# Up projection of the ConvFFN: unsplit fp32 weights as the moving operand, tokens stationary in four 32-column quarters of the array

### Which function is being tuned?

```python
x = x + rmsnorm(mix @ w_out, norm_post_mix)
h2 = rmsnorm(x, norm_pre_ffn)                       # 512 tokens x 1024
up = causal_dwconv(h2 @ w_up, conv_f_w, conv_f_b)   # 1024 -> 5632, 3 taps over tokens
u_gate, u_val = jnp.split(up, 2, axis=-1)
y = jax.nn.gelu(u_gate, approximate=True) * u_val   # 2816 channels
x = x + rmsnorm(y @ w_down, norm_post_ffn)
```

### Which lines change?

The rows of `g_f` stay fp32 and the tiles of up are read from `w_raw` directly. For each k block eight matmuls are issued: four with 32 own tokens (two token groups, two halves of the channels) stationary in one quarter of the array's columns and 256 channels moving, and four with 32 tokens that begin with the halo, 128 channels each. The result lies in the bank as 128 partitions x 384. Two ScalarE copies scale it, and three fp32 transposes with 128x128 operands turn it into the former layout. The rms column is spread to the 128 partitions by eight one-column matmuls. A slot of an up tile is now free when TensorE has done the tile, not when VectorE has split it.

```diff
-            split_hi(TILE["up0a"]) ... split_hi(TILE["up0b"])          # ScalarE
             for b in range(2):
                 act.wait_ge(h2_turned, b + 1)
-                blocks4(bank[2 + b][:, 0:KT * M], g_hi, b).then_inc(h2_hi_ready, 1)
-            for n in range(TILE["up1a"], TILE["up2b"]):
-                split_hi(n)
+                blocks4(bank[2 + b][:, 0:KT * M], g_f, b).then_inc(h2_ready, 1)
...
-                A(u_tm[g % 2][0:M, :], bank[4 + g % 2][0:M, :], ACT.Copy, scale=rs_c[0:M, 2:3]).then_inc(up_read, 1)
+                A(u_own[g % 2][:, :], bank[4 + g % 2][:, 0:HALF // 2], ACT.Copy, scale=rs_q[:, 0:1]).then_inc(up_read, 1)
+                A(u_halo[g % 2][:, :], bank[4 + g % 2][:, HALF // 2:HALF // 4 * 3], ACT.Copy, scale=rs_q[:, 1:2])\
+                    .then_inc(up_read, 1)
...
-                if g < N_UPG - 2:
-                    split_lo(n + 4)                                     # VectorE
...
             def up_turn(g):
-                turn4(bank[6 + g % 2], u_tm[g % 2], 0).then_inc(up_turned, 1)
+                turned = bank[6 + g % 2][:, 0:4 * M].rearrange("p (a b m) -> p a b m", a=2, b=2)
+                MM(bank[6 + g % 2][:, 0:4 * M].rearrange("p (v m) -> p v m", v=4)[:, :, 0:32], u_halo[g % 2][:, :],
+                   ident[:, :].rearrange("p (q m) -> p q m", q=4), start=True, stop=True, is_transpose=True)
+                for v in range(2):
+                    ins = MM(turned[:, :, v, HALO:M], u_own[g % 2][:, P * v:P * v + P],
+                             ident[:, :].rearrange("p (a m) -> p a m", a=2), start=True, stop=True, is_transpose=True)
+                ins.then_inc(up_turned, 1)
+
+            def up_tile(psum, n, k0, first, last):
+                slot = RAW_SLOT[n]
+                pe.wait_ge(w_landed[slot], 16 * RAW_SLOT[:n + 1].count(slot))
+                for k in range(KT):
+                    for q in range(4):
+                        t, c = HALO + 32 * (q % 2), HALF * k + HALF // 2 * (q // 2)
+                        MM(psum[32 * q:32 * q + 32, 0:HALF // 2], g_f[:, k0 + k, t:t + 32],
+                           w_raw[slot][:, c:c + HALF // 2], start=first and k == 0, stop=False, skip_group_check=True)
+                    for q in range(4):
+                        c = HALF * k + HALF // 4 * q
+                        ins = MM(psum[32 * q:32 * q + 32, HALF // 2:HALF // 4 * 3], g_f[:, k0 + k, 0:32],
+                                 w_raw[slot][:, c:c + HALF // 4], start=False, stop=last and k == KT - 1,
+                                 skip_group_check=True)
+                return ins.then_inc(tile_done, 1)
...
-                    half_tile(psum, TILE[f"up{g}" + "ab"[b]], block_of(g_hi), block_of(g_lo), KT * b, b == 0, b == 1)
-                if g:
+                    up_tile(bank[4 + g % 2], TILE[f"up{g}" + "ab"[b]], KT * b, b == 0, b == 1)
+                if g == 0:
+                    ...                                                 # the eight matmuls that spread the rms column
+                else:
                     up_turn(g - 1)
```

More of the change, by code:

```diff
@@ L163, in layer @@
         ffn, ffn_end = over(off_h)
-        g_hi = ffn("g_hi", [P, KD, M], F32R)
-        g_lo = ffn("g_lo", [P, KD, M], F32R)
+        g_f = ffn("g_f", [P, KD, M])
         yf = ffn("yf", [P, KF, OWN])
-        u_tm = [ffn(f"u_tm{s}", [P, HALF]) for s in range(2)]
+        u_own = [ffn(f"u_own{s}", [P, HALF // 2]) for s in range(2)]
+        u_halo = [ffn(f"u_halo{s}", [P, HALF // 4]) for s in range(2)]
+        rs_q = ffn("rs_q", [P, 2])
         u_c = [ffn(f"u_c{s}", [P, 4, OWN]) for s in range(2)]
@@ L365, in layer @@
         h2_turned = sem("h2_turned")
-        h2_hi_ready = sem("h2_hi_ready")
+        rs_spread = sem("rs_spread")
+        rs_q_ready = sem("rs_q_ready")
         h2_ready = sem("h2_ready")
@@ L429, in tile @@
                 m = before(RAW_SLOT, n)
-                if m >= TILE["down0"]:
+                if m >= TILE["up0a"]:
                     sp.wait_ge(tile_done, m + 1)
@@ L811, in rms_halves @@
                 A(r, r, ACT.Exp, scale=-0.5).then_inc(rs, 1)
-            split_hi(TILE["up0a"])
             rms_halves(M, lambda b: bank[b][0:M, :], lambda b: (tile_done, TILE[f"out{b}b"] + 1), 0,
                        out_squared, out_half, out_ln, out_rs)
-            split_hi(TILE["up0b"])
             for b in range(2):
                 act.wait_ge(h2_turned, b + 1)
-                blocks4(bank[2 + b][:, 0:KT * M], g_hi, b).then_inc(h2_hi_ready, 1)
-            for n in range(TILE["up1a"], TILE["up2b"]):
-                split_hi(n)
+                blocks4(bank[2 + b][:, 0:KT * M], g_f, b).then_inc(h2_ready, 1)
             rms_halves(M, lambda b: x1[0:M, HALF * b:HALF * b + HALF], lambda b: (x1_ready, b + 1), 2,
                        x1_squared, x1_half, x1_ln, x1_rs)
+            act.wait_ge(rs_spread, 1)
+            A(rs_q[:, :], bank[2][:, 0:2], ACT.Copy).then_inc(rs_q_ready, 1)
             def gelu(g):
@@ L842, in first_tap @@
                       bias=col(pv, c + FFN_TAPS), scale=col(pv, c + FFN_TAPS - 1)).then_inc(gate_tap2, 1)
-            act.wait_ge(x1_rs, 1)
+            nc.scalar.preload_act_table(ACT.Gelu_apprx_tanh)
+            act.wait_ge(rs_q_ready, 1)
             for g in range(N_UPG):
[L847 to L851, removed]
                 act.wait_ge(tile_done, TILE[f"up{g}b"] + 1)
@@ L855, in _ @@
                     act.wait_ge(up_turned, g - 1)
-                A(u_tm[g % 2][0:M, :], bank[4 + g % 2][0:M, :], ACT.Copy, scale=rs_c[0:M, 2:3]).then_inc(up_read, 1)
+                A(u_own[g % 2][:, :], bank[4 + g % 2][:, 0:HALF // 2], ACT.Copy, scale=rs_q[:, 0:1]).then_inc(up_read, 1)
+                A(u_halo[g % 2][:, :], bank[4 + g % 2][:, HALF // 2:HALF // 4 * 3], ACT.Copy, scale=rs_q[:, 1:2])\
+                    .then_inc(up_read, 1)
                 if g:
                     first_tap(g - 1)
-                if g < N_UPG - 2:
-                    split_hi(n + 5)
                 if g >= 2:
@@ L1186, in _ @@
             split_lo(TILE["out1b"])
-            split_lo(TILE["up0a"])
             dve.wait_ge(x_again, 16)
@@ L1206, in _ @@
                                        in1=h2_tm[0:M, cols], op0=ALU.mult, op1=ALU.add).then_inc(h2_scaled, 1)
[L1207 to L1211, removed]
             for b in range(2):
@@ L1246, in gated @@
                 V.tensor_tensor(yf[:, 2 * g:2 * g + 2, :], uc[:, 0:2, :], uc[:, 2:4, :], ALU.mult).then_inc(y_made, 1)
-            split_lo(TILE["up1b"])
             for g in range(N_UPG):
-                n = TILE[f"up{g}a"]
-                if g < N_UPG - 2:
-                    split_lo(n + 4)
+                taps(g)
                 if g:
[L1254 to L1260, removed]
+                    gated(g - 1)
             gated(N_UPG - 1)
@@ L1543, in up_turn @@
             def up_turn(g):
-                pe.wait_ge(up_read, g + 1)
+                pe.wait_ge(up_read, 2 * g + 2)
                 if g >= 2:
@@ L1549, in up_turn @@
                     pe.wait_ge((r_ready, i_ready)[g], HEADS)
-                turn4(bank[6 + g % 2], u_tm[g % 2], 0).then_inc(up_turned, 1)
+                turned = bank[6 + g % 2][:, 0:4 * M].rearrange("p (a b m) -> p a b m", a=2, b=2)
[19 more added lines that the diff above has]
+                return ins.then_inc(tile_done, 1)
             pe.wait_ge(mix_ready, 2)
             for g in range(N_UPG):
-                psum = bank[4 + g % 2][0:M, :]
                 if g >= 2:
-                    pe.wait_ge(up_read, g - 1)
+                    pe.wait_ge(up_read, 2 * g - 2)
                 for b in range(2):
@@ L1559, in _ @@
                         pe.wait_ge(h2_ready, b + 1)
-                    half_tile(psum, TILE[f"up{g}" + "ab"[b]], block_of(g_hi), block_of(g_lo), KT * b, b == 0, b == 1)
-                if g:
+                    up_tile(bank[4 + g % 2], TILE[f"up{g}" + "ab"[b]], KT * b, b == 0, b == 1)
+                if g == 0:
+                    pe.wait_ge(x1_rs, 1)
+                    for q in range(4):
+                        t = HALO + 32 * (q % 2)
+                        MM(bank[2][32 * q:32 * q + 32, 0:1], ident[0:M, t:t + 32], rs_c[0:M, 2:3], start=True, stop=True)
+                    for q in range(4):
+                        ins = MM(bank[2][32 * q:32 * q + 32, 1:2], ident[0:M, 0:32], rs_c[0:M, 2:3],
+                                 start=True, stop=True)
+                    ins.then_inc(rs_spread, 1)
+                else:
                     up_turn(g - 1)
```

### Where does the old version spend its time?

The page is one execution under the profiler, slowest core; times in us unless marked ns, Lnnn a source line. Parts: engine busy times, 40 slices in busy tenths (PEclk is TensorE's granted clock), DMA queues, the critical chain, the costliest instruction groups (busy, mean ns, idle before and its releaser), DMA issues.

```text
span 386.4 us, 4769 instructions; the slowest of 8 cores (380.6 to 386.4 us)
## 1 busy us (share of the span) xinstructions
PE 365.6 (95%) x1706; PEld 250.9 (65%) x1706; DVE 305.6 (79%) x447; ACT 245.2 (63%) x318; POOL 45.2 (12%) x78
## 2 busy tenths in 40 slices
PE   7999999999999999999999989977999999989994
PEld 4988686867778888768668667633665655545331
DVE  0665987769897805898888988999999999999721
ACT  3465653778775508778777949764567897867311
POOL 1010002040505000501404103110000000000000
PEclk9999999999999999999999999996999999999998
DMA  7993385423536110539259566868499999998961
GB/s 214 322 361 123 123 298 180 165 122 109 219 109 220 60 48 19 215 109 345 91 217 329 173 198 255 327 204 346 142 322 345 349 365 348 354 330 301 303 262 27
DMA packets 13382, 86.46 MB, mean 224 GB/s; under 512 B 1496, under 2 KB 2152, under 8 KB 3375
## 3 DMA queue, kind: packets, MB, share of 16 engines
q1 hardware_dynamic: 12649, 85.63, 63.2%
q10 hardware_dynamic: 710, 0.53, 0.5%
HBM read 85.36 MB, written 0.26 MB: 222 GB/s over the span
## 4 chain that ended last, share of the span: by engine, by line
DVE 48%; PE 37%; issue 7%; ACT 7%; ACTq 1%; POOL 0%; DVEq 0%; POOLq 0%
DVE w_lo L881 24%; PE bank L1318 6%; PE bank L1578 5%; PE bank L1313 5%; PE bank L1314 5%; DVE xc L1016 3%; DVE u_c L1237 3%; ACT w_hi L553 3%; PE bank L1388 3%; PE bank L1392 3%; PE bank L1389 3%; PE bank L1296 3%; DVE l L1040 2%; DVE f_t L996 1%; DVE pq L996 1%
## 5 line engine op out<-in xcount | busy, mean ns | idle before, releaser
L881 DVE TENSOR_TENSOR w_lo<-w_raw,w_hi 128x2048 fp32r<-128x2048 f32 x66 | 149.1, 2282 | 12.6 <-ACT w_hi L553 12.5
L553 ACT ACTIVATE w_hi<-w_raw 128x2048 fp32r<-128x2048 f32 x63 | 118.8, 1908 | 1.3 <-PE bank L1318 1.2
L1313 PE MATMUL bank<-w_hi,h_hi 128*66 128x512 f32 (+1 forms) x144 | 57.8, 401 | 0.0
L1314 PE MATMUL bank<-w_hi,h_lo 128*66 128x512 f32 (+1 forms) x144 | 56.6, 393 | 0.0
L1388 PE MATMUL bank<-h_hi,w_hi 128*128 128x512 f32 x128 | 51.4, 401 | 0.0
L1389 PE MATMUL bank<-h_lo,w_hi 128*128 128x512 f32 x128 | 50.4, 394 | 0.0
L1318 PE MATMUL bank<-w_lo,h_hi 128*66 128x512 f32 (+1 forms) x144 | 39.4, 395 | 1.8 <-DVE w_lo L881 1.8
L1313 PE MATMUL bank<-w_hi,g_hi 128*66 128x512 f32 x88 | 34.8, 396 | 0.3 <-issue 0.3
L1314 PE MATMUL bank<-w_hi,g_lo 128*66 128x512 f32 x88 | 34.6, 393 | 0.0
L1392 PE MATMUL bank<-h_hi,w_lo 128*128 128x512 f32 x128 | 32.4, 395 | 0.0
L1318 PEld LDWEIGHTS bank<-w_lo,h_hi 128*66 128x66 f32 (+1 forms) x144 | 22.6, 159 | 13.4 <-DVE w_lo L881 3.8
(11 more groups left out here) (190 smaller groups left out, 552.7 us busy)
## 6 DMA issues: line engine op xcount, KB each, us to landing
w_raw<-weights_dram SPq DMA_DIRECT2D x77, 1024.0 KB, 7.1
x_in<-x_dram SPq DMA_DIRECT2D x4, 512.0 KB, 11.3
lru_w<-lru_w_dram SPq DMA_DIRECT2D x1, 1024.0 KB, 19.5
v_own<-v_tm ACTq DMA_DIRECT2D x2, 132.0 KB
x<-x_dram SPq DMA_DIRECT2D x1, 264.0 KB
g_post<-gains_dram SPq DMA_DIRECT2D x1, 264.0 KB
g_pref<-gains_dram SPq DMA_DIRECT2D x1, 264.0 KB
valid<-there_dram SPq DMA_DIRECT2D x1, 256.0 KB, 19.5
```

Source lines behind the costliest of these rows:

```text
L553: A(w_hi[PART_SLOT[n]][:, :], w_raw[RAW_SLOT[n]][:, :], ACT.Copy).then_inc(hi_ready, 1)
L881: V.tensor_tensor(w_lo[PART_SLOT[n]][:, :], w_raw[RAW_SLOT[n]][:, :], w_hi[PART_SLOT[n]][:, :].bitcast(F32), ALU.subtract).then_inc(lo_rea ...
L1313: MM(psum, xh, part_of(w_hi, n, k), start=first, stop=False)
L1314: return MM(psum, xl, part_of(w_hi, n, k), start=False, stop=False)
```

### How long did it take before?

| | |
|---|---|
| median of 3 runs | 387.35 us (387.04 to 388.29) |
| profiled execution, time | 388.14 us |
| its span on the slowest core | 386.4 us |
| busy TensorE / VectorE / ScalarE | 365.6 / 305.6 / 245.2 us |
| spans of the eight cores | 380.6 to 386.4 us |

### Did it help?

New time over old: 1.0073, so slower.

| | before | after |
|---|---|---|
| median | 387.88 us (17 runs) | 390.81 us (17 runs) |
| ratio | | 1.0073, 95% interval 1.0053 to 1.0094 |
| span of the slowest core in the profile | 386.4 us (core 3) | 390.1 us (core 4) |
| spans of the eight cores | 380.6 to 386.4 us | 381.3 to 390.1 us |
| up stage on the eight cores | 69.1 us on each | 67.5 to 74.9 us, mean 71.9 |

The kernel is slower by 0.7%. VectorE and ScalarE lost their work as forecast; the time did not follow.

What follows compares the result with a forecast made beforehand. With the splits gone, the weight stream and TensorE's fp32 matmuls bound: up 63 us to near 354, last tile near 371.5, matmuls 1.75 and tail 6 make span 379.5, with waiting and 1 us to time 381.5 us, range 377 to 399.

Steps and rivals of the forecast that it cites:

- VectorE and ScalarE off the path: Up stage: removing the splits means neither bounds any more; VectorE had been busy 10.00 of 10 us.
- A tile of up costs TensorE 2.6 us: Up stage: if four quarters overlap, a k block costs 0.44 us for own columns plus 0.22 us for the halo.
- Its turn: Up stage: the turn of each group, put at about 0.5 us, part of 5.7 us a group.
- Up takes 11 x 5.7 = 63 us and ends near 354: Whole up stage: 11 groups of 5.7 us, turns of about 0.5 us included, where up had run from 291.67 to 360.80.
- Then the stream bounds, with its last tile near 371.5 us: Up's end and down: the weight stream, kept full, sets the pace and lands the last tile near 371.5 us.
- 379.5 had been forecast: Kernel's end: span after the last tile near 371.5, one tile of matmuls (1.75 us) and 6 us behind the last matmul.
- The way to slower, named with 438 us, two quarters at a time: Up: short fp32 passes overlap only two at a time, k block 1.3 us, up 120 us; slower by over 0.3% overall 0.40.
- The milder form, issue of passes and loads at 3.2 us a tile: Up: issuing 64 passes and 64 weight loads a tile costs 3.2 us, giving 392 us; no chance of its own.

### Why was the prediction wrong?

The prediction was 381.5 us with a range of 377 to 399, and faster as the likelier side. The kernel took 390.81 us against 387.88: inside the range, on the other side.

- **VectorE and ScalarE off the path: right.** VectorE fell from about 10 us busy in 10 to between 2 and 4.4.
- **A tile of up costs TensorE 2.6 us, because fp32 passes in four quarters overlap: right.** A k block starts every 0.65 us. Its turn was put at 0.5 us a group; 5.8 us a group less two tiles of 2.6 us leaves 0.6 us.
- **Up takes 11 x 5.7 = 63 us and ends near 354: this is the step that failed.** It took 67.5 to 74.9 us, 73.8 on the slowest core, and ended at 364.4. The sum had TensorE's columns and no term for its instructions. Weight loads and passes, 256 instructions, are used up in 5.6 to 5.8 us, while the block of instructions that follows often needs over 6 us to come through DMA engines full of weights (3.9 us until its packet begins, 1 us for the packet, 1.4 us until TensorE goes on). On the slowest core eight blocks began with a break of 0.35 to 1.95 us. Three runs showed the cause. With seven eighths of the bytes of nearly all up tiles left out and every instruction kept, a group (two tiles and a turn) took 5.81 us while the stream was at 45 GB/s and 6.4 to 6.5 us in the same run as soon as it was back at 333 GB/s; that kernel took 383.5 us. With the stream full and 48 instead of 128 loads and passes a tile, up took 62.9 us on all four cores at full clock. With 96 of them it took 63.3 us on all six cores at full clock, and no break was left. So the main cause of the measured outcome is instruction fetch behind the weight stream: 10.5 us of the 73.8 us on the slowest core.
- **How the 10.5 us divide.** The slowest core, laid pass by pass beside the run with the quiet stream over the first 1250 of its 1455 passes, was 8.7 us behind: 7.1 us came about at the nine starts of instruction blocks and 1.6 us in one stretch where the granted clock was 0.50, the 1.2 GHz level, from 319.0 to 322.4 us. Between the blocks nothing was lost; the rest of the 10.5 us came in the last 205 passes. Over all of up the seven longest breaks exceed the usual 0.2 us between starts by 5.3 us, and what else was lost at the starts of blocks is shorter breaks and quarters out of step, where the timeline shows groups of 2, 3 or 6 passes in place of 8. The half clock followed the longest break (1.95 us, at 317.3 us). It followed a break of 2.50 us on another core as well, and did not on a third whose break was as long, so a break does not always bring it.
- **Then the stream bounds, with its last tile near 371.5 us: not in the changed kernel, but so once the breaks are gone.** In the changed kernel the weights of up lay ready for 10 us and more, and down ran back to back, 19.1 us after up, as before. With three quarters of the instructions, the last tile landed at 370.7 us, TensorE waited for it, and the span of that core was 378.6 us; 379.5 had been forecast. The six cores at full clock ended between 378.0 and 383.0 us, so the slowest of them still missed it by 3.5 us.
- **The way to slower, named with 438 us, two quarters at a time: did not happen.** The milder form, issue of passes and loads at 3.2 us a tile, was priced at 392 us, where its own terms make 394: up 11 x 6.9 = 76 us, then 26 us to the end. It comes near the measured time (up took 71.9 us in the mean, less the turns 3.0 us a tile) by luck: issue itself keeps up, as 5.81 us a group with a quiet stream shows, and it was the supply of instructions that did not.

The balance from the slowest core before to the slowest after: up began 1.1 us earlier (291.7, 290.6) and took 4.7 us longer (69.1, 73.8), down and the tail 0.1 us; 386.4 to 390.1 us. The spread matters too. Up paced by VectorE took 69.1 us on every core; paced by instruction fetch it took 67.5 us on one core and 74.9 on another, and the chip's time is that of the unluckiest.

### What carries over to other kernels?

Count instructions as a rate: loads and passes per microsecond beside a saturated DMA stream are a bound of their own. Here blocks of 256 instructions in 5.6 to 5.8 us starved and blocks in about 7.4 us did not, at 330 to 340 GB/s of weights. When an engine stops inside a run of instructions without waits, and the profile calls it "issue", look whether the breaks lie 256 instructions apart and whether a 16 KB packet of the instruction queue ends just before; then widen the instructions, or thin the stream. Both took the breaks away here. Thinning it left weights out, so it shows the cause and is no change to keep as it stands; widening brought a lower clock on some cores (below).

### What did the runs show of the hardware?

- An instruction packet of 16 KB took about 1 us, where there was a break TensorE went on 1.2 to 1.7 us after its end (1.3 to 1.5 us on core 4), and in the changed kernel the packet began 1.4 to 5.5 us after the start of the block before, over all eight cores (4.8 us on core 4 from 296.62 to 301.43 us), against about 0.5 us when the stream was quiet. Under about 3.4 us fits into a block of 5.8 us, and that is why some blocks began without a break and one core's up took 67.5 us. With 48 loads and passes a tile, 256 instructions last about 14 us, and there the packets began within 2 us beside the same full stream (starts of blocks counted off, not seen as breaks). Why the rate of use matters, and whether a packet waits behind those of all tiles issued or only shares the engines, was not tried.
- In both kernels with the full stream and without breaks (48 and 96 loads and passes a tile), some cores were granted 0.81 of the clock, between the levels of 1.2 and 2.4 GHz, from 4 to 10 us into up until down was over. In the profiled executions these were cores 4 to 7 in one and cores 0 and 1 in the other. By the mean clocks of all 12 executions the cores fell in pairs, 0 with 1, 2 with 3, 4 with 5, 6 with 7, from one pair to all four, and all 12 took 394.3 us or more. The changed kernel did so at most once in 17 runs (410.8 us), the one with the quiet stream in none of 4. The Trainium skill ("TensorE: Matmul & The Clock Gate", section "Seeing it yourself") states a peak-current limit of 13/16 for a whole die once three of its cores run dense matmuls; 0.81 agrees with that number, two cores of a die alone do not agree with the whole die. What set it off here was not tested, so it stays open whether wider matmuls would gain the chip any time: in these two runs they did not.
